# Decoder layer on eight cores: constants and positions fetched earlier, affine parts among the MLP tiles, a tangent in place of a three-step sigmoid

### What is the reference?

```python
h = layer_norm(x, ln_in_g, ln_in_b)
q_g, k_g, v_g, r_g, a_lr, q_lat, kv_lat, gate_logits = split(h @ w_in)
log_a = log_sigmoid(a_lr @ w_gla_a2 + b_gla_a2) / 16
o_gla = rms_norm(gla_chunked(q_g * 128**-0.5, k_g, v_g, log_a), gla_norm_g)   # 4 heads, state 128 x 256
y_gla = (o_gla * silu(r_g)) @ w_o_gla
q  = rms_norm(q_lat) @ w_q_b ; kv = rms_norm(c_kv) @ w_kv_b                   # 8 heads, rotary part of 64
y_mla = causal_softmax_attention(q, kv, rope(positions)) @ w_o_mla
h = layer_norm(alpha * h + (sigmoid(g0) * y_gla + sigmoid(g1) * y_mla) @ w_out)    # ln1
h = layer_norm(alpha * h + square(relu(h @ w_ff1)) @ w_ff2)                        # ln2
```

### What does the change do?

The identity and the triangular mask (CST) are fetched first on ScalarE's queue, and the decay weights (WA2) get a semaphore of their own that TensorE waits on only at their first use. The positions for the rotary tables are requested before x of group 1 instead of after it. The eight fp32 affine instructions after ln1 move from ahead of the MLP to a place behind Relu of tiles 8 to 15 of the first half. In group 1 alone the logarithms of the softmax sums, their spreading over the partitions and the scaling of the output stand at other tiles. In GLA the sigmoid of r, three ScalarE passes, becomes tanh(r/2); VectorE forms (tanh + 1) r, which is twice silu(r), and the factor of two goes into the RMS norm's scale and epsilon, both times 4. After the fourth tanh of a pair a one-column Exp is added.

```diff
+def sums_places(g):
+    return [((1, 2), (2, 2), 2), ((2, 5), (4, 6), -1), ((2, 4), (3, 5), 5), ((2, 4), (3, 5), 5)][g]
@@ pe_program
-            pe.wait_ge(const_in, 32)
+            pe.wait_ge(const_in, 16)
...
-                    if p > 0 and i in ((1, 2) if g == 0 else (2, 4)):
-                        spread_sums(p - 1, int(i > (1 if g == 0 else 2)))
+                    if p > 0 and i in sums_places(g)[0]:
+                        spread_sums(p - 1, sums_places(g)[0].index(i))
...
                         claim('z', g, h)
+                        pe.wait_ge(wa_in, 16)
@@ act_program
-            def rstd(key, nfeat, ready, t=1):
+            def rstd(key, nfeat, ready, t=1, times=1.0):
                 act.wait_ge(*T.full(*key))
-                e.activation(TMP[:, t, :], T[key], AF.Ln, bias=RMS_EPS, scale=1.0 / nfeat).then_inc(T.empties(*key), 1)
+                e.activation(TMP[:, t, :], T[key], AF.Ln, bias=RMS_EPS * times, scale=times / nfeat).then_inc(T.empties(*key), 1)
...
-                rstd(('gstat', g, h), 256, g_rstd, h % 2)
+                rstd(('gstat', g, h), 256, g_rstd, h % 2, 4.0)
...
-                    n = act.step(e.activation(t, T[('r', g, c)], AF.Exp, scale=-1.0))
-                    act.wait_step(n)
-                    sigmoid_tail(t, r_sig)
+                    e.activation(t, T[('r', g, c)], AF.Tanh, scale=0.5).then_inc(r_sig, 1)
+                    if tt == 3:
+                        act.step(e.activation(LST[:, pair, 15:16], ONES[:, 0:1], AF.Exp))
...
+            e.dma_start(out=CST[:, :], in_=cst_d[:, :]).then_inc(const_in, 16)
             e.dma_start(out=PV[:, :], in_=pv_d[:, :]).then_inc(pv_in, 16)
...
-                    if p > 0 and i == (2 if g == 0 else 3):
-                        log_sum_of(g, 2 * p - 2)
-                    if p > 0 and i == (2 if g == 0 else 5):
-                        log_sum_of(g, 2 * p - 1)
+                    for hl in range(2):
+                        if p > 0 and i == sums_places(g)[1][hl]:
+                            log_sum_of(g, 2 * p - 2 + hl)
...
-                for c in range(8):
-                    act.wait_ge(h_ready, h_count(g, 1, c, 1))
-                    e.activation(R32[:, c, :], R32[:, c, :], AF.Identity, bias=pvc(PV_LN1_B + c), scale=pvc(PV_LN1_G + c)).then_inc(ln_out, 1)
                 for hf in range(2):
                     for j in range(16):
...
                         e.activation(TMP[:, j % 4, :], T[('f1', g, hf, j // 4, j % 4)], AF.Relu).then_inc(T.empties('f1', g, hf, j // 4, j % 4), 1)
+                        if hf == 0 and j >= 8:
+                            c = j - 8
+                            act.wait_ge(h_ready, h_count(g, 1, c, 1))
+                            e.activation(R32[:, c, :], R32[:, c, :], AF.Identity, bias=pvc(PV_LN1_B + c), scale=pvc(PV_LN1_G + c)).then_inc(ln_out, 1)
@@ dve_program
-                        if p > 0 and i == (2 if g == 0 else 5):
+                        if p > 0 and i == sums_places(g)[2]:
                             attention_out(g, p - 1)
+                        if p > 1 and i == 0 and sums_places(g)[2] < 0:
+                            attention_out(g, p - 2)
...
-                        e.tensor_tensor(r_slot(c), r_slot(c), T[('r', g, c)], ALU.mult).then_inc(T.empties('r', g, c), 1)
+                        e.scalar_tensor_tensor(r_slot(c), r_slot(c), 1.0, T[('r', g, c)], ALU.add, ALU.mult).then_inc(T.empties('r', g, c), 1)
@@ sp_program
-            e.dma_start(out=CST[:, :], in_=cst_d[:, :]).then_inc(const_in, 16)
-            e.dma_start(out=WA2[:, :], in_=wa2_d[:, :]).then_inc(const_in, 16)
+            e.dma_start(out=WA2[:, :], in_=wa2_d[:, :]).then_inc(wa_in, 16)
...
+                if g == 0:
+                    fetch_positions()      # the four position transfers, taken out of keep_rope
                 if g + 1 < NG:
                     fetch_x(g + 1)
                     if g == 0:
                         keep_rope()
```

More of the change, by code:

```diff
@@ L323, in build_program @@
         w_in = [sem(f"weights_in{i}") for i in range(NSLOT)]
-        const_in, pv_in = sem("constants_in"), sem("parameters_in")
+        const_in, pv_in, wa_in = sem("constants_in"), sem("parameters_in"), sem("decay_weights_in")
         x_in = [sem(f"x_in{i}") for i in range(4)]
@@ L1289, in dve_program @@
             x_normalise_first(3)
-            dve.wait_ge(const_in, 32)
+            dve.wait_ge(const_in, 16)
             dve.wait_ge(pv_in, 16)
@@ L1363, in dve_program @@
                 attention_sums(g, 3)
+                if sums_places(g)[2] < 0:
+                    attention_out(g, 2)
                 attention_out(g, 3)
@@ L1458, in fetch_x, with fetch_positions @@
                             e.dma_start(out=XF[:, 2 * q:2 * q + 2, :], in_=xt_d[2 * q * P:(2 * q + 2) * P, g * TG:(g + 1) * TG].rearrange("(a p) t -> p a t", p=P)).then_inc(xt_in, 16)
-            def keep_rope():
+            def fetch_positions():
                 sp.wait_ge(*T.done('kv', 0, 1, 3))
@@ L1465, in keep_rope @@
                     e.dma_start(out=POSB[32 * q:32 * q + 32, :], in_=pos_d[0:1, q * TG:(q + 1) * TG].partition_broadcast(32)).then_inc(pos_in, 16)
+            def keep_rope():
                 sp.wait_ge(sin_raw, 2)
```

### What does the profiler show before the change?

One profiled execution on the slowest core, in us unless ns is written; L12 is line 12 of the kernel. 1 busy time (PEld: TensorE's weight loads), 2 busy tenths in 40 slices (PEclk: granted clock), 3 DMA queues, 4 the chain that ended last, 5 costly groups with the idle time before them and its releaser, 6 DMA issues.

```text
span 1536.4 us, 23096 instructions; the slowest of 8 cores (1517.9 to 1536.4 us)
## 1 busy us (share of the span) xinstructions
PE 1372.1 (89%) x7376; PEld 652.2 (42%) x7376; DVE 748.9 (49%) x1347; ACT 803.0 (52%) x1349; POOL 81.0 (5%) x156
## 2 busy tenths in 40 slices
PE   2869988689988998899998998989999999988996
PEld 1323446234433444544433344544443334436455
DVE  4743456436464355636264345563645334555234
ACT  2447576214455766713347677561445767657125
POOL 0000000000000000000000000000000000000000
PEclk9989999889998999999999999999999999999998
DMA  6535758958682756898792276699777216656781
GB/s 143 94 58 88 132 102 158 210 107 150 134 177 60 132 112 116 183 181 142 154 175 58 56 138 110 110 207 167 135 156 152 56 28 124 123 103 117 138 157 63
DMA packets 42469, 192.40 MB, mean 125 GB/s; under 512 B 4961, under 2 KB 7137, under 8 KB 25458
## 3 DMA queue, kind: packets, MB, share of 16 engines
q0 software_dynamic: 21888, 152.18, 56.8%
q1 hardware_dynamic: 20178, 38.45, 8.1%
q10 hardware_dynamic: 288, 0.30, 0.2%
HBM read 327.62 MB, written 15.47 MB: 223 GB/s over the span
## 4 chain that ended last, share of the span: by engine, by line
PE 71%; ACT 10%; DVE 7%; issue 6%; DMA 5%; DVEq 0%; SPq 0%; ACTq 0%; POOLq 0%
PE psb L432 48%; PE psb L644 4%; PE psb L681 4%; PE psb L594 3%; PE psb L455 2%; PE psb L598 2%; DMA ws<-wstream 2%; DMA TMP<-pos 2%; DMA WA<-wa 1%; ACT Sbf L893 1%; DVE Sst L1157 1%; ACT R L1020 1%; PE psb L607 1%; PE psb L622 1%; DVE xin L1109 1%
## 5 line engine op out<-in xcount | busy, mean ns | idle before, releaser
L432 PE MATMUL psb<-Rb,ws 128*128 128x512 bf16 x2096 | 489.9, 388 | 36.8 <-ACT TMP L1026 20.3
L432 PE MATMUL psb<-AR,ws 128*128 128x512 bf16 (+1 forms) x2432 | 470.2, 347 | 24.6 <-DVE R L1424 16.6
L432 PEld LDWEIGHTS psb<-AR,ws 128*128 128x128 bf16 x2432 | 235.6, 98 | 241.7 <-issue 42.7
L432 PEld LDWEIGHTS psb<-Rb,ws 128*128 128x128 bf16 x2096 | 204.0, 99 | 299.1 <-issue 81.5
L1026 ACT ACTIVATE TMP<-psb 128x512 f32<-128x512 f32 x128 | 74.0, 594 | 227.1 <-PE psb L432 207.5
L996 ACT ACTIVATE AR<-psb 128x1024 bf16<-128x1024 f32 (+1 forms) x144 | 139.0, 974 | 77.9 <-PE psb L598 75.9
L1443 POOL DMA_DIRECT2D ws<-wstream x152 | 80.8, 532 | 1411.6 <-PE psb L432 1273.3
L1407 DVE TENSOR_TENSOR AR<-TMP 128x512 bf16<-128x512 f32 x128 | 86.2, 688 | 100.6 <-ACT TMP L1026 100.4
L644 PE MATMUL psb<-AR,V 128*128 128x512 bf16 (+3 forms) x320 | 86.5, 362 | 33.7 <-DVE AR L1355 18.0
L923 ACT ACTIVATE AR<-R 128x256 bf16<-128x256 f32 (+1 forms) x104 | 48.0, 461 | 120.1 <-DVE R L1239 64.9
L594 PE MATMUL psb<-AR,KT 128*128 128x512 bf16 (+3 forms) x320 | 85.3, 357 | 4.2 <-DVE TMP L1344 4.1
(11 more groups left out here) (158 smaller groups left out, 1523.5 us busy)
## 6 DMA issues: line engine op xcount, KB each, us to landing
ws<-wstream POOLq DMA_DIRECT2D x132, 1024.0 KB, 9.8
ws<-wstream POOLq DMA_DIRECT2D x8, 768.0 KB, 10.3
xin<-x SPq DMA_DIRECT2D x12, 512.0 KB, 12.7
AR<-x_features SPq DMA_DIRECT2D x12, 512.0 KB, 22.8
h_spill<-AR SPq DMA_DIRECT2D x24, 256.0 KB, 23.0
out<-TMP SPq DMA_DIRECT2D x24, 256.0 KB, 3.5
R<-h_spill SPq DMA_DIRECT2D x24, 256.0 KB, 4.5
ws<-wstream POOLq DMA_DIRECT2D x8, 512.0 KB, 9.4
```

The lines of the kernel that those rows point to most:

```text
L432: ins = e.matmul(T[key][0:m, 0:cols.stop - cols.start], wv[:, kc, col0:col0 + m], rhs[kc][:, cols], start=(kc == 0), stop=(kc == n - 1))
```

### What were the times without the change?

| | us |
|---|---|
| median of 3 runs (lowest to highest) | 1554.58 (1534.61 to 1680.14) |
| profiled execution, time | 1538.42 |
| its span (slowest core; all cores 1517.9 to 1536.4) | 1536.4 |
| TensorE / ScalarE / VectorE busy | 1372.1 / 803.0 / 748.9 |
| granted TensorE clock, mean of that core | 0.970 |
| one function table load on ScalarE (5 in the kernel) | 1.28 |

### What did the forecast say?

TensorE is busy for 89% of the span, so only moments in which it waits can give time back: 13 + 19 + 11 + 6 + 2 = 51 us off the profiled 1538.4 gave 1487 us, with 1468 to 1512 for 8 times in 10.

### Faster or slower?

Slower: a run takes 1.0% more time than it did.

The changed kernel took 1553.99 us (median of 20 runs) against 1537.59 us for the kernel before. The ratio is 1.0105 with a 95% interval of 1.0077 to 1.0133, so it is 1% slower. Some runs of every kernel are slow through a state of the chip (here up to 1735 us), so the ratios leave them out, and the median of the others, called the compared runs, is given where it matters: for the changed kernel 1552.8 us.

What follows compares the result with a forecast made beforehand.

Steps and rivals of the forecast that it cites:

- The affine parts, 19 us: MLP entry: eight affine parts ahead of the first Relu cost TensorE 20.3 us over four groups; moving them gives 19 us.
- between hidden tiles 8 to 15 they fit: MLP: Relu (0.59 us) and an affine part (0.80 us) stay under a hidden tile's 1.73 us.
- The positions, 11 us: Group 0's second down projection stands still 16.6 us; positions asked for ahead of x give 11 us, some stall remaining.
- The start, 13 us: TensorE's first transposes, with identity ahead and decay weights on their own semaphore, end near 18.6 instead of 33.5 us: about 13 us.
- The tangent, 6 us: GLA's sigmoid of r: one ScalarE pass for three shrinks 11.8 us of bf16-state waits; with sixteen table loads, 6 us gained.
- Group 1's logarithms, 2 us: Logarithms and the late output, moved in group 1 alone: 2 us gained.
- The rival named: Table loads obstruct each pair (16 x 2.6 us = 41 us), start stays bound by weight blocks: about 1540 us; within 2%, 0.04.
- the forecast's view of the MLP: MLP: moving the affine parts gains 19 us and asking for the positions early gains 11 us.

### Why was the prediction wrong?

Forecast were 1487 us and a gain of 51 us; measured were 1553.99 us against 1537.59.

**Main cause.** Moving the fp32 affine parts away from the MLP's entry took a 5 us wait of TensorE away, and that wait had been spacing the weight requests. Without it the second weight request of the MLP goes out 4.1 instead of 10.3 us after the first (core 4, group 1). The third x tile of the next group is asked for in the same microsecond and lands in 30.2 us, where the kernel before asked 8 us later and had it 14 us on. VectorE has that tile's statistics ahead of the last four squares of the hidden layer's first half. So on the slowest core TensorE waits 52.8 us in three groups for squares where it had waited 20.3 us in four for Relu.

Four runs show it. The kernel before with this move alone took 1555.2 us. The changed kernel with the affine parts put back took 1527.6, and with seven useless ScalarE passes in the place of the old wait 1527.3. The changed kernel in which one weight block per group is asked for only once x has landed took 1505.7. The time from the third x tile's request to its statistics goes with them (median of the 8 cores in groups 0, 1 and 2, from the starts of the instructions in the traces):

| kernel | us |
|---|---|
| before | 13.1, 10.2, 11.1 |
| changed | 30.6, 29.5, 27.8 |
| before, with the affine move alone | 31.5, 28.1, 29.7 |
| changed, affine parts put back | 12.3, 10.2, 9.6 |
| changed, with seven useless passes | 10.7, 10.2, 10.7 |
| changed, with one weight block held | 12.8, 12.9, 11.5 |

**The affine parts, 19 us.** The step that failed was "between hidden tiles 8 to 15 they fit", taken as the whole account. They do fit: Relu's wait fell from 20.3 to 2.0 us, and group 3, which fetches no x, got 6.4 us shorter. I priced the removed wait and put what it had kept apart at nothing. In its place came the 52.8 us of waits for squares. The rows to read were the landing of x (14 us, with VectorE already waiting 4.3 us for it in group 1 on core 4) and a DMA busy share of 0.84 and 0.90 in the two stretches of group 0's MLP (235 to 314 us).

**The positions, 11 us.** The mechanism was right: that wait fell from 16.6 to 3.8 us. With the affine parts put back, so that Relu's wait was as before, group 0's MLP up to its second half was 8.5 us shorter, which is the positions' part; with the affine parts moved and one weight block held it was 14.3 us shorter. In the changed kernel the 17.6 us wait for x stands in the same group and took it back: group 0's MLP came out 1.9 us longer.

**The start, 13 us.** It gave 7.8 us. I had read it from one core, the slowest, which had waited longest for the constants: 27.2 us, where the others waited 20.2 to 25.8. On that core the transposes did end 13.1 us earlier (20.4 instead of 33.5 us), in the median of the cores 6.2 us (23.3 instead of 29.5). Two sizes were off. The last x tile came later: in the kernel before the fourth tile's statistics began anywhere from 13.4 to 21.2 us (median 14.7), and in the changed one from 13.9 to 21.8 (median 17.3). And the transposes ended 2.8 to 3.0 us behind the last normalised tile on six cores and 1.3 us on two, where 1.6 had been forecast. Why x lands 2.6 us later in the median is not tested; the constants now travel beside x instead of behind it.

**The tangent, 6 us.** It gave nothing. TensorE's waits for the bf16 state went from 11.8 to 10.5 us only, since they end with VectorE's state update and ScalarE's copy, which the sigmoid had only overlapped: with it gone ScalarE sits idle 1.6 to 1.7 us instead of 0.3 for the state update ahead of that copy (core 4, group 1). Against that, the logarithms and exponentials of the next gate need another table than the tangent:

```profile
568.82 0.71 ACT L846 ACTIVATE TMP<-psb,NBG 128x512 f32<-128x512 f32 x1
569.61 1.28 ACT L840 ACT_TABLE_LOAD   x1
570.90 0.63 ACT L840 ACTIVATE TMP<-TMP 128x512 f32<-128x512 f32 x1
```

(ScalarE's timeline of the kernel after, core 4, group 1: start us, us, instruction.) The number of loads was forecast rightly, 16 more (21 instead of 5), at 1.28 us each. But the one-column Exp that was to fetch the table early loads none, and the load comes at the first Ln, in the gate. The Trainium skill, "ScalarE: Activation LUTs", section "Table sets: the hidden batching unit", puts exp and tanh in one set and exp and ln in another. By that rule the Exp finds its function in the tangent's set, and the trace agrees. TensorE's wait at the gates grew from 10.2 us in 4 places to 16.0 in 8, and behind it the granted clock was 0.78 in 575 to 582 us (core 4), where the kernel before has 1.00 in the stretch that answers to it (579.5 to 585 us). The clock lay between the levels of 1.2 and 2.4 GHz, so for part of that stretch it was at the lower one. The stretch from GLA's end through the branch projection grew by some 3 us in each group. With the tangent undone the medians were 5 to 6 us lower, both in the changed kernel (1547.1 against 1552.8 us) and in the one with a weight block held (1500.5 against 1505.7), and in the traces the end came 4.6 and 5.8 us earlier. The intervals of the timed runs do not confirm a cost of that size.

**Group 1's logarithms, 2 us.** They gave 4.3 us.

**The rival named.** The strongest way to the other side was given as 16 table loads at 2.6 us each in TensorE's way and a start bound by weights, at 1540 us. No run shows a load at 2.6 us; each took 1.28, with the next instruction right behind it. The loads did cost something, but they were not the cause. The rival that happened, a faster TensorE calling for its weights earlier and starving x, was not named.

With x out of the way (one weight block per group held until x had landed) the forecast's view of the MLP holds up: 1505.7 us, some 29 us under the kernel before. There the MLPs are 28.3 us shorter in the traces, where 19 + 11 had been forecast for them. That this lies so near is in part luck, since the positions gave less than forecast and the affine move more, 6.4 us in a group instead of 5, through the clock behind the wait.

### What carries over to other kernels?

A wait that you take away may be what spaces the transfers: before removing it, list the requests that will now go out earlier and see who shares the DMA engines with them in that stretch. When two queues are both full, one with small packets gets few bytes; holding back a large prefetch that is not needed soon, until a small transfer has landed, gave some 47 us here for one more semaphore wait in each of three groups. And read a start-up time from all cores, not from the slowest.

### What did the runs show of the hardware that I had not expected?

- Two full queues shared the engines by packets, not by bytes: 195 packets with 1.47 MB beside 197 with 0.44 MB in 10 us.
- The same 512 KB transfer on the same queue took 10.7 or 30.2 us in the same stage of the work (core 4, group 1), depending on when one 1 MB request of the other queue went out.
- While TensorE stood still for x, from 655 to 665 us, its granted clock was 0.58, and from 665 to 675 us, at work again from 668.2, it was 0.57, so most of that second stretch ran at 1.2 GHz. The windows of the kernel after, core 4 (stretch, its us, busy us and count of TensorE's matmuls, its weight loads, VectorE, ScalarE and GpSimd, granted clock, DMA share, GB/s):

```profile
655.00:665.00 10.00, 0.00 (x0) 0.00 (x0) 0.00 (x0) 0.00 (x0) 0.00 (x0) 0.58 0.98 220
665.00:675.00 10.00, 6.48 (x17) 2.32 (x19) 5.94 (x11) 0.42 (x2) 0.00 (x0) 0.57 0.05 20
```

The DMA engines were busy for 0.98 of the first stretch and 0.05 of the second: the prefetch that crowded x out had filled all four slots, and then there was nothing to ask for until TensorE had used one.
